# A norm's logarithm and root ahead of the first tanh of the feed-forward, later chunks, and a moved load

**Trace summary.** One profiled execution on the slowest core, in us unless ns is written; L12 is line 12 of the kernel. 1 busy time (PEld: TensorE's weight loads), 2 busy tenths in 40 slices (PEclk: granted clock), 3 DMA queues, 4 the chain that ended last, 5 costly groups with the idle time before them and its releaser, 6 DMA issues.

```text
span 4744.5 us, 110179 instructions; the slowest of 8 cores (4728.3 to 4744.5 us)
## 1 busy us (share of the span) xinstructions
PE 4387.0 (92%) x37800; PEld 2879.5 (61%) x37800; DVE 2179.5 (46%) x4532; ACT 2314.2 (49%) x5031; POOL 554.3 (12%) x1479
## 2 busy tenths in 40 slices
PE   4777799999999989999999999999999999999998
PEld 2444466666666656666666666666666666666665
DVE  3666544354354354454444444435435434444443
ACT  3677755455465465455455454545545543222221
POOL 0111111111111111111111111111111111000000
PEclk8899999999999999999999999999999999999999
DMA  6210255565555555564565455556455456586675
GB/s 151 75 50 26 57 94 98 104 139 97 103 136 93 97 133 97 98 143 91 108 138 91 96 127 95 98 103 138 88 100 124 80 100 154 109 157 129 133 138 100
DMA packets 153464, 508.47 MB, mean 107 GB/s; under 512 B 16480, under 2 KB 94432, under 8 KB 127200
## 3 DMA queue, kind: packets, MB, share of 16 engines
q0 software_dynamic: 56496, 348.45, 42.4%
q1 hardware_dynamic: 96432, 152.99, 10.2%
HBM read 782.31 MB, written 67.50 MB: 179 GB/s over the span
## 4 chain that ended last, share of the span: by engine, by line
PE 83%; DVE 6%; issue 4%; ACT 4%; DMA 2%; SPq 0%; DVEq 0%; POOL 0%; ACTq 0%; POOLq 0%
PE ps L342 83%; ACT sb_pt L350 1%; DVE sb_qh L377 1%; DMA sb_h<-xT 1%; DMA sb_bx<-bS 1%; DVE sb_nx L356 1%; ACT L350 1%; DVE sb_qh L353 1%; DVE sb_hn L356 1%; DVE sb_h L356 0%; ACT sb_nx L350 0%; DVE sb_act L363 0%; DVE sb_kh L377 0%; ACT sb_rstd L350 0%; ACT sb_sg L350 0%
## 5 line engine op out<-in xcount | busy, mean ns | idle before, releaser
L342 PE MATMUL ps<-sb_hn,sb_wb 128*128 128x344 bf16 x12288 | 1990.7, 310 | 60.8 <-DVE sb_sg L356 33.2
L350 ACT ACTIVATE sb_pt<-ps 128x512 bf16<-128x512 f32 (+4 forms) x2624 | 1296.7, 536 | 924.2 <-PE ps L342 912.8
L342 PEld LDWEIGHTS ps<-sb_hn,sb_wb 128*128 128x128 bf16 x12288 | 1188.6, 98 | 678.2 <-issue 89.1
L342 PE MATMUL ps<-sb_act,sb_wb 128*128 128x344 bf16 x6528 | 1033.1, 310 | 11.0 <-DVE sb_act L363 4.0
L342 PE MATMUL ps<-sb_qh,sb_kh 128*128 128x512 bf16 (+4 forms) x3648 | 897.1, 297 | 32.0 <-ACT sb_pt L350 28.5
L342 PEld LDWEIGHTS ps<-sb_act,sb_wb 128*128 128x128 bf16 x6528 | 632.4, 98 | 336.6 <-issue 22.2
L342 PEld LDWEIGHTS ps<-sb_vh,sb_pt 128*128 128x128 bf16 x9792 | 591.0, 97 | 258.5 <-issue 40.0
L342 PE MATMUL ps<-sb_vh,sb_pt 128*128 128x65 bf16 x9792 | 719.7, 194 | 12.3 <-DVE sb_rc L369 7.4
L384 POOL TENSOR_SCALAR_AFFINE_SELECT sb_pt<-sb_pt 128x128 bf16<-128x128 bf16 (+1 forms) x1088 | 345.7, 325 | 2257.6 <-ACT sb_pt L350 2091.2
L350 ACT ACTIVATE sb_sg<-ps 128x344 f32<-128x344 f32 x576 | 264.7, 459 | 591.6 <-PE ps L342 581.7
L356 DVE SCALAR_TENSOR_TENSOR sb_sg<-sb_sg,ps 128x344 f32<-128x344 f32 x528 | 269.8, 511 | 565.5 <-ACT sb_sg L350 541.0
(11 more groups left out here) (68 smaller groups left out, 2466.9 us busy)
## 6 DMA issues: line engine op xcount, KB each, us to landing
sb_wb<-wst POOLq DMA_DIRECT2D x176, 1024.0 KB, 8.4
sb_wb<-wst POOLq DMA_DIRECT2D x96, 896.0 KB, 8.1
sb_wb<-wst POOLq DMA_DIRECT2D x96, 704.0 KB, 7.2
sb_h<-xT SPq DMA_DIRECT2D x20, 1376.0 KB, 9.5
nS<-sb_nx SPq DMA_DIRECT2D x24, 688.0 KB, 4.5
sb_hn<-nS SPq DMA_DIRECT2D x24, 688.0 KB, 5.3
sb_bx<-bS SPq DMA_DIRECT2D x24, 688.0 KB, 12.8
hS<-sb_h SPq DMA_DIRECT2D x12, 1376.0 KB, 9.7
```

The lines of the kernel that those rows point to most:

```text
L342: return P.op("pe", lambda e: e.matmul(out, lhsT, rhs, start=start, stop=stop), reads, writes, inc)
L350: return P.op("act", lambda e: e.activation(out=out, in_=in_, func=func, **kw), reads, writes)
```

**Timings so far.**

- time, median of 3 runs: 4750.06 us (4746.55 to 5162.48)
- profiled execution, its own time: 4746.01 us
- its span on the slowest core: 4744.5 us (cores 4728.3 to 4744.5)
- TensorE matmuls busy: 4387.0 us, 92%
- VectorE busy: 2179.5 us, 46%
- ScalarE busy: 2314.2 us, 49%
- chain that ended last, by engine: PE 83%, DVE 6%, issue 4%, ACT 4%, DMA 2%

**Computes.**

```python
def hybrid_layer(h, ...):                    # 2 layers; h is (16, 2064, 1024)
    z = rmsnorm(h, g_mix) @ w_in             # pooling input, latents, two gates
    a = pool_mixer(u, pool_w, pool_scale)
    b = mla_attention(...)                   # 16 heads, causal, 2064 positions
    merged = sigmoid(gate_a) * (a @ w_pa) + sigmoid(gate_b) * (b @ w_pb)
    h = h + merged @ w_o
    hn = rmsnorm(h, g_ffn)                   # x * rsqrt(mean(x*x) + eps) * g
    return h + (silu(hn @ w_gate) * (hn @ w_up)) @ w_down
```

**Modification.** The sum of squares, Ln and Exp of the second half's feed-forward norm are put in ahead of the first gate's Tanh, no longer behind it. The pause before the eight chunks of the first half's norm goes from 3000 to 4000 ns of planned time, that of the second half's from 3000 to 5000 ns. The load of the attention outputs for the first span of a pass is put in as the last unit of the attention, no longer as the first unit of the token work of the next stretch.

```diff
                 if b == 1 and m == 1:
-                    put("n", norm_fin(0, l, SM_GFFN, hn, hnB), None, 3000.0)
+                    put("n", norm_fin(0, l, SM_GFFN, hn, hnB), None, 4000.0)
...
             def late():
                 gate_mm(0, 0, 0)
                 square_late(None, None)
+                put("n", norm_fin(1, l, SM_GFFN, hn, hnB), None, 5000.0)
                 gate_out()
-                put("n", norm_fin(1, l, SM_GFFN, hn, hnB), None, 3000.0)
...
         def tokens(n):
-            out = [(0.0, lambda: load_span(load_b, n * NSPAN))]
+            out = []
...
-        weave(attention(0, 0, "dve"), first_latents(1) + pre, bgrun)
+        weave(attention(0, 0, "dve") + [(0.0, lambda: load_span(load_b, 0))], first_latents(1) + pre, bgrun)
         deep[0] = False
-        weave(attention(1, 0, "act"), tokens(0), bgrun, 1.03)
-        weave(attention(0, 1, "act"), tokens(1), bgrun, 1.03)
-        weave(attention(1, 1, "act"), tokens(2), bgrun, 1.03)
+        weave(attention(1, 0, "act") + [(0.0, lambda: load_span(load_b, 1 * NSPAN))], tokens(0), bgrun, 1.03)
+        weave(attention(0, 1, "act") + [(0.0, lambda: load_span(load_b, 2 * NSPAN))], tokens(1), bgrun, 1.03)
+        weave(attention(1, 1, "act") + [(0.0, lambda: load_span(load_b, 3 * NSPAN))], tokens(2), bgrun, 1.03)
```

**After the run.** The kernel needs nearly the same time, 0.4% more.

The change makes the kernel slower by 0.4%: the ratio to the kernel before is 1.004, 95% interval 1.0027 to 1.0053. The runs that this compares took 4757.98 to 4780.42 us with the change and 4746.5 to 4751.55 us without it. In other runs the cores of a die had a lower granted clock and took longer (the median of all ten with the change is 4958.94 us), so ratios go by the faster runs alone, and a die's median span, the median over its four cores, is taken where all four had a granted clock of 0.977 or more. The profiled execution took 4757.98 us, and its slowest core 4756.4 us.

What follows compares the result with a forecast made beforehand. TensorE was taken to bound the kernel (92% busy). 5 to 13 us less in nine woven spans and 1 us more in each of the three last gave 2 to 10 us less: 4741 us, between 4722 and 4758.

Steps and rivals of the forecast that it cites:

- 1 us more in each of the three last: In the three last spans, which have no attention to cover the later Tanh: 1 us more in each.
- 5 to 13 us less in the nine woven spans: Gate's multiplication freed of the chunk ahead but Tanh later: 0.5 to 1.5 us less in each of nine woven spans.
- 24 table loads less, off the path for the most part: Two activation-table loads fewer in each of twelve spans: 31 us of half-idle ScalarE, most of it off the path.
- The moved load gains nothing: Load of the attention outputs: it waits for the attention's last stores either way, already directly behind them in its queue.
- The forecast's own way to a slower kernel: Where no chunk stood ahead of the gate's multiplication, Tanh comes about 2.3 us later; in all twelve spans 4775 us.

Runs made afterwards that it cites:

- run 551: Not a follow-up run: the words are from "TensorE had run 551 matmuls", a count of matmuls ahead of each of the two waits.

**Why the prediction was wrong.**

The forecast was 4741 us, 2 to 10 us less than before, and a range up to 4758 us; the kernel became slower by 0.4% and took 4757.98 to 4780.42 us. **The main cause is the last pass, which has no attention woven in: with the change in its three spans alone the kernel's ratio is 1.0035 (interval 1.0021 to 1.0049), and with the change in the other nine spans alone the slowdown is gone (the median span of a die's four cores is 4734.3 us, and 4736.5 us in the kernel before).** There TensorE has nothing else to do while the norm's chunks (the eight VectorE multiplications that finish it) and the first Tanh come later; by the starts of its matmuls in the two traces the whole change loses 4.8, 3.2 and 5.7 us at the three starts of the feed-forward. Of the parts, the longer pauses alone made the kernel slightly faster (ratio 0.9985), with 15.3 us gained in the nine woven spans and 9.8 us lost in the last pass; the reorder on top of them leaves 6.2 us of that gain and makes the loss 13.7 us.

- *"1 us more in each of the three last": the step that failed.* The three spans of the last pass were priced at 3 us for the later Tanh, and they cost 13.7 us. For the later Tanh alone 1 us was near: with the reorder alone the three places lose 0.9, 2.4 and 0.9 us. What the step put at nothing, without a reason, is that the longer pauses also act where no attention fills them; the wait for the norm's chunks was not among the two that the change was said to touch (for the gates' multiplications and for the attention outputs). With the pauses alone those places lose 3.3, 3.2 and 3.3 us: the first gate waits 2.44 us for its chunks, where it waited 1.26 us, five chunks of the second half come ahead of the third gate's multiplication (0.98 us of waiting), and the second half's first gate waits 0.65 us for the last of them. With the whole change the waits make 3.2 us in a span where the clock stays up, and the rest of the 13.7 us comes with matmuls at the lower clock behind them. The trace before showed the warning: the last pass already waited 1.26 us for the same chunks, so every delay of them was on the path.
- *5 to 13 us less in the nine woven spans: right at these places.* The whole change gains 6.2 us there, though with the change in these spans alone a die's median span is only 2.2 us less. So was the reason that the gain would be small: the gate's multiplication on VectorE would be free of the chunk ahead of it, but Tanh would come later. In one woven place TensorE's wait for it is 3.67 us before, 0.64 us with the pauses alone and 2.89 us with the reorder on top. The two parts aim at the same wait, and the second undoes most of what the first gains.
- *24 table loads less, off the path for the most part: right.* They went from 73 to 49, and ScalarE's busy time fell by 28.7 us; with the reorder alone, which takes the same loads away, the ratio is 1.0018 (interval 0.9977 to 1.0058). By the Trainium skill ("ScalarE: Activation LUTs", What ACT_TABLE_LOAD costs) every switch to a different set takes a load of about 1283 ns and a drain of about 1380 ns. The trace agrees with the first figure, 1283 ns for a load, and shows no such drain: a root ends at 4312.72 us, the load starts at 4312.73, and the next activation begins 1.30 us later, at 4314.03.
- *The moved load gains nothing: right.* Put in alone it gives the very program of the kernel before: there, too, the load stands directly behind the attention's last stores in its queue (stores from 1719.47 us, load from 1726.36 us). TensorE's wait for the attention outputs was 12.9 us before and is 14.9 us after.
- *The forecast's own way to a slower kernel named one part of the loss.* It had Tanh later by 2.3 us in all twelve spans, which makes 4775 us. Tanh is in fact later by 2.24 us in the last pass (4.94 us behind the gate's first matmul, 2.70 us before). But the root is then done earlier, and with the reorder alone a later wait of 1.20 us is gone: 0.9 us is lost where the first wait grew by 2.2 us. The pauses' share was in neither forecast.

What stays open: the steps in the last pass differ from core to core by up to 3 us, with the clock after a wait, and no run shows why the clock falls behind one wait and not behind an equal one. The loss at the end of the third attention was not tried by itself. It is 2.5 us with the whole change, 1.6 us with the change in the woven spans alone and 5.1 us with the reorder alone; with the last pass alone changed and with the pauses alone 1.0 and 0.1 us are gained there. The loss stands in the three runs that have the reorder in the woven spans and in neither of the others, but single cores run from 3.8 us gained to 8.4 us lost, each from one execution, and the cause is not shown.

**What to carry to other kernels.**

A pause that gains in a stretch with filler work can cost in a stretch without it, as here (15.3 us gained, 9.8 us lost): look for the part of the program that runs alone, read its waits by itself, and price the change there too. When two parts of a change aim at the same wait, take each alone: here the longer pauses by themselves made the kernel faster (ratio 0.9985, interval 0.9971 to 0.9998), and with the reorder on top it became slower (1.004, 1.0027 to 1.0053). Work that an engine off the path no longer has to do (31 us of table loads) says nothing about the time until the wait behind it is named.

**What the runs showed of the hardware.**

The same wait does not always cost the same. With the whole change, TensorE waited 2.43 us for the norm's chunks at each of the three starts of the last pass's feed-forward (core 5). Behind the first wait eight matmuls took 2.42 us, and behind the second 1.33 us:

```profile
4040.94 2.42 PE L342 MATMUL ps<-sb_hn,sb_wb 128*128 128x344 bf16 x8 [2.43 <-DVE sb_hn L356]
...
4309.09 1.33 PE L342 MATMUL ps<-sb_hn,sb_wb 128*128 128x344 bf16 x8 [2.43 <-DVE sb_hn L356]
```

The stretches show the granted clock between the DMA share and the busy times (PE, PEld, DVE, ACT, POOL busy, clock, DMA share, GB/s):

```profile
4041.00:4044.00 3.00, 3.00 (x11) 1.51 (x12) 0.00 (x0) 0.00 (x0) 0.00 (x0) 0.50 1.09 202
4309.00:4312.00 3.00, 2.91 (x20) 1.98 (x21) 0.00 (x0) 0.36 (x2) 0.00 (x0) 1.00 0.97 180
```

The clock is at 0.50, the lower of its two levels (1.2 GHz), in the one and at 1.00 in the other, after the same idle time. Ahead of each of the two waits TensorE had run 551 matmuls of the same shape with no gap of 0.1 us, in 80.2 and 82.9 us. The first 16 matmuls behind the wait took 4.01 us at the first start (4040.94 to 4044.95) and 2.33 us at the second (4309.09 to 4311.42): 1.68 us, as much as the two steps of this core, 4.8 and 3.2 us, differ by. At the third start the clock was 0.61 over 4 us (4576 to 4580), and this core's step is 4.1 us.
